# Attention mask added in PSUM, sink added on ScalarE, first three FFN weight pieces taken block by block

**Trace summary.** How to read it: one execution, slowest core, us unless ns; L and a number is a source line. 1 busy time by engine, 2 the same in 40 slices (tenths; PEclk the granted TensorE clock), 3 DMA queues, 4 the chain that set the end, 5 groups by cost and what they waited for, 6 DMA issues and landing times.

```text
span 7492.8 us, 96172 instructions; the slowest of 8 cores (7470.0 to 7492.8 us)
## 1 busy us (share of the span) xinstructions
PE 5690.9 (76%) x26272; PEld 2464.5 (33%) x26272; DVE 3140.6 (42%) x4623; ACT 1532.3 (20%) x2371; POOL 196.1 (3%) x373
## 2 busy tenths in 40 slices
PE   2996467796994787779969675669969767778796
PEld 1442122342441332334424331224424323333342
DVE  1125544323226666652232445452232366666413
ACT  1112122312113111131131212231131221111311
POOL 0000000000000000000000000000000000000000
PEclk9997557898996888889989875579979878888898
DMA  8222000342222342324422210004422123433121
GB/s 155 50 53 40 0 0 12 57 87 53 50 42 41 67 94 59 83 40 91 79 43 44 41 40 0 1 12 83 87 38 49 35 48 80 79 81 81 29 45 49
DMA packets 74041, 396.17 MB, mean 53 GB/s; under 512 B 8934, under 2 KB 12774, under 8 KB 37416
## 3 DMA queue, kind: packets, MB, share of 16 engines
q0 software_dynamic: 52112, 346.12, 25.0%
q1 hardware_dynamic: 21400, 43.91, 1.8%
HBM read 727.70 MB, written 8.39 MB: 98 GB/s over the span
## 4 chain that ended last, share of the span: by engine, by line
PE 66%; DVE 16%; DMA 6%; issue 6%; ACT 5%; DVEq 0%; SPq 0%; ACTq 0%; POOLq 0%; POOL 0%
PE ps L279 65%; DVE A L801 4%; DVE TMP L292 4%; DMA WR<-dft 4%; ACT H L288 2%; DVE LNA L584 2%; DVE LNB L309 1%; DMA WR<-adaw 1%; DMA TMP<-dec 1%; ACT X L288 1%; DVE A L799 1%; DVE LNA L309 1%; DVE A L809 1%; ACT ABSB L288 1%; PE ps L882 1%
## 5 line engine op out<-in xcount | busy, mean ns | idle before, releaser
L279 PE MATMUL ps<-H,WR 128*128 128x512 bf16 (+1 forms) x11168 | 2372.2, 373 | 507.5 <-ACT H L288 278.8
L279 PE MATMUL ps<-A,WR 128*128 128x512 bf16 x7232 | 1674.7, 389 | 96.2 <-DMA WR<-dft 45.8
L279 PEld LDWEIGHTS ps<-H,WR 128*128 128x128 bf16 x11168 | 1054.3, 99 | 1820.5 <-issue 653.2
L279 PEld LDWEIGHTS ps<-A,WR 128*128 128x128 bf16 x7232 | 715.7, 100 | 1080.8 <-issue 333.2
L292 DVE TENSOR_TENSOR A<-TMP,ps 128x512 bf16<-128x512 f32 x528 | 362.8, 688 | 1576.0 <-PE ps L279 1560.8
L279 PE MATMUL ps<-A 64*128 64x128 bf16 (+2 forms) x2000 | 497.1, 379 | 420.4 <-DVE A L809 357.0
L309 DVE SCALAR_TENSOR_TENSOR X<-X,TMP 128x512 f32<-128x512 f32 x288 | 199.5, 693 | 1144.7 <-ACT TMP L288 1144.6
L288 ACT ACTIVATE TMP<-ps 128x512 f32<-128x512 f32 x564 | 335.6, 596 | 1572.8 <-PE ps L279 1572.7
L288 ACT ACTIVATE TMP<-ps,MOD 128x512 f32<-128x512 f32 x288 | 197.9, 687 | 1450.4 <-PE ps L279 1450.4
L279 PEld LDWEIGHTS ps<-A 64*128 64x128 bf16 (+1 forms) x2000 | 173.9, 120 | 832.2 <-issue 831.9
L288 ACT ACTIVATE A<-ps 128x512 bf16<-128x512 f32 (+2 forms) x448 | 246.4, 554 | 942.8 <-PE ps L279 911.8
(11 more groups left out here) (86 smaller groups left out, 3069.5 us busy)
## 6 DMA issues: line engine op xcount, KB each, us to landing
WR<-w POOLq DMA_DIRECT2D x88, 1024.0 KB, 8.8
WR<-adaw POOLq DMA_DIRECT2D x72, 1024.0 KB, 8.8
WR<-dft POOLq DMA_DIRECT2D x64, 1024.0 KB, 9.4
WR<-w POOLq DMA_DIRECT2D x64, 704.0 KB, 6.6
WR<-hwin POOLq DMA_DIRECT2D x36, 1024.0 KB, 9.6
TMP<-dec SPq DMA_DIRECT2D x80, 256.0 KB, 2.8
WR<-wqkv POOLq DMA_DIRECT2D x12, 1024.0 KB, 9.3
X<-xT SPq DMA_DIRECT2D x8, 768.0 KB, 31.4
```

The source lines that it names most:

```text
L279: e.matmul(o, l, r, start=st, stop=sp), reads=[lhsT, rhs], writes=[ps_view])
```

**Starting point.**

| | before |
|---|---|
| time, median of 2 runs | 7492.92 us (7487.96 to 7497.88) |
| the profiled execution's own time | 7493.98 us |
| its span (core 1, the slowest) | 7492.8 us |
| spans of the 8 cores | 7470.0 to 7492.8 us |
| mean granted TensorE clock | 0.838 of full speed |
| TensorE matmul busy | 5690.9 us (76%) |
| VectorE busy | 3140.6 us (42%) |
| ScalarE busy | 1532.3 us (20%) |
| chain that ended last | TensorE 66%, VectorE 16%, DMA 6%, issue 6%, ScalarE 5% |
| one 1,024 KB weight load, issue to landing | 8.8 us |

**Task.**

```python
def swiglu(h, w1, w2):                    # D_MODEL 1024, D_FF 2816
    g, u = jnp.split(h @ w1, 2, axis=-1)
    return (jax.nn.silu(g) * u) @ w2

def attn_latent(...):                     # 16 heads of 64, 4 KV heads, WINDOW = BLOCK = 128
    ...
    valid = (jnp.abs(qi[:, None] - kj[None, :]) <= WINDOW) & (kj >= 0)[None] & (kj < L)[None]
    s_loc = jnp.einsum('bqkgd,bskd->bkgqs', qb, kb).astype(jnp.float32) * ATTN_SCALE
    s_loc = jnp.where(valid, s_loc, NEG_INF)
    s_ctx = jnp.einsum('bqkgd,bckd->bkgqc', qb, k_ctx).astype(jnp.float32) * ATTN_SCALE
    p = jax.nn.softmax(jnp.concatenate([s_loc, s_ctx, sink_logits(sink, B, BLOCK)], -1), axis=-1)
    ...
```

**Change tried.** The 0/1 mask that VectorE multiplied into the exponentials becomes a mask of 0 and -30000 that a matmul with the identity writes into the scores' PSUM bank, ahead of the four score matmuls, which add to it. The sum of denominator and sink moves from one VectorE operation to four ScalarE activations with a bias. In `ffn` the first three pieces of w1 are loaded together and run block by block, followed by three background pieces in a row; the other eight go as they did.

```diff
-        self.MASKS = self.sb("MASKS", 256, BF16, gran=256)
+        self.MASKS = self.sb("MASKS", 1024, BF16, gran=512)
+        self.IDB = self.sb("IDB", 128, BF16, gran=128)
...
     def ffn(self, li, s, w1_d, w2_d):
...
-        for pc in range(11):
+        def unit(base, pc, b):
+            for pr in range(2):
+                j = pc * 2 + pr
+                psg = self.ps_next()
+                psu = self.ps_next()
+                for half, ps in ((0, psg), (1, psu)):
+                    off = pr * 256 + half * 128
+                    for kc in range(KC):
+                        self.mm(ps.v(0, 512), self.WR.v(base + kc * 512 + off, base + kc * 512 + off + 128),
+                                self.H.v(kc * NTOK + b * TB, kc * NTOK + (b + 1) * TB), kc == 0, kc == KC - 1)
+                t = self.tmp_next()
+                self.act(t, psg.v(0, 512), AF.Silu)
+                self.tt(self.A.vb(j * NTOK + b * TB, j * NTOK + (b + 1) * TB), t, psu.v(0, 512), ALU.mult)
+
+        GP = NSLOTS
+        bases = [self.wload(w1_d[fi, pc], KC * 512) for pc in range(GP)]
+        for b in range(NB):
+            for pc in range(GP):
+                unit(bases[pc], pc, b)
+        self.bg(GP)
+        for pc in range(GP, 11):
             base = self.wload(w1_d[fi, pc], KC * 512)
             for b in range(NB):
...
+                unit(base, pc, b)
             self.bg()
...
+            if mask is not None:
+                self.mm(psS.v(0, 512), self.IDB.v(0, 128), self.MASKS.v(mask * 512, (mask + 1) * 512), True, False)
             for jj in range(4):
                 qv = A.vb(AQ + (qc0 + jj) * NTOK + qt * 128, AQ + (qc0 + jj) * NTOK + (qt + 1) * 128, p0, p1)
-                self.mm(psS.v(jj * 128, (jj + 1) * 128), kview, qv, True, True)
+                if mask is None:
+                    self.mm(psS.v(jj * 128, (jj + 1) * 128), kview, qv, True, True)
+                else:
+                    self.mm(psS.v(jj * 128, (jj + 1) * 128), kview, qv, False, jj == 3)
...
             self.act(pt, psS.v(0, 512), AF.Exp, scale=0.125)
-            if mask is not None:
-                mv = self.MASKS.v(mask * 128, (mask + 1) * 128)
-                pt3 = pt.ap.rearrange("p (h q) -> p h q", h=4)
-                m3 = mv.ap.unsqueeze(1).broadcast_to([128, 4, 128])
-                self.S.op("dve", lambda e, o=pt3, m3=m3: e.tensor_tensor(o, o, m3, ALU.mult),
-                          reads=[pt, mv], writes=[pt])
...
-        l3 = psL.v(0, 512, p0, p1).ap.rearrange("p (h q) -> p h q", h=4)
-        es = self.ESINK.v(g * 4, g * 4 + 4, p0, p1)
-        es3 = es.ap.unsqueeze(2).broadcast_to([64, 4, 128])
-        self.S.op("dve", lambda e, o=rt3, a=l3, b=es3: e.tensor_tensor(o, a, b, ALU.add),
-                  reads=[psL.v(0, 512), es], writes=[rt])
+        for hh in range(4):
+            rv = View(rt.ap[:, hh * 128:(hh + 1) * 128], rt.keys)
+            self.act(rv, psL.v(hh * 128, (hh + 1) * 128, p0, p1), AF.Identity,
+                     bias=self.ESINK.v(g * 4 + hh, g * 4 + hh + 1, p0, p1))
         self.S.op("dve", lambda e, o=rt.ap: e.reciprocal(o, o), reads=[rt], writes=[rt])
```

More of the change, by code:

```diff
@@ L326, in build @@
         rope_d = self.dram_in("rope", [128, 2048])
-        masks_d = self.dram_in("masks", [128, 256])
+        masks_d = self.dram_in("masks", [128, 1024])
         ident_d = self.dram_in("ident", [128, 128])
@@ L391, in build @@
         S.dma("sp", self.SINKB.v(0, 32), sinkb_d, slot="c5")
-        S.dma("pool", self.MASKS.v(0, 256), masks_d, slot="c6")
+        S.dma("pool", self.MASKS.v(0, 1024), masks_d, slot="c6")
+        S.dma("pool", self.IDB.v(0, 128), ident_d, slot="c11")
         S.op("dve", lambda e: e.memset(self.ONESK.h[:, :], 1.0), writes=[self.ONESK.v(0, 128)])
@@ L1109, in _layout_common @@
     qq = np.arange(128)[None, :]
-    out["masks"] = np.concatenate([(qq <= kk), (kk <= qq)], axis=1).astype(f)
+    m_lo = np.where(qq <= kk, 0.0, -30000.0)
+    m_hi = np.where(kk <= qq, 0.0, -30000.0)
+    out["masks"] = np.concatenate([np.tile(m_lo, (1, 4)), np.tile(m_hi, (1, 4))], axis=1).astype(f)
     out["ident"] = np.eye(128, dtype=f)
```

**Outcome.** Change in run time: +1.0%.

The changed kernel took 7579.94 us (median; 7577.95 to 7584.51) against 7492.92 us for the kernel before: 87 us or 1.2% longer. The ratio on record is 1.0103 (95% interval 1.0070 to 1.0137). It is a little lower than that of the medians: the means 7580.9 and 7503.4 us give it, and one run of the kernel before with 7538.59 us is in the second.

What follows compares the result with a forecast made beforehand. Attention was taken as bound by alternating TensorE steps at 1.2 GHz and VectorE's unit-end denominator, reciprocal and product. Attention -50 - 10 + 48 + 29 = +17 us, FFN loads +20: 7493 + 17 + 20 = 7530 us, range 7465 to 7570.

Steps and rivals of the forecast that it cites:

- the sink's term: Attention unit ends: four ScalarE activations instead of one operation, about 0.4 us longer at 36 of 48 ends, two layers: +29 us.
- the ends taken to be off the chain: Attention: only some 36 of 48 unit ends per layer were counted as adding time, through a shared PSUM bank or query-column dependency.
- The masks' term: Attention scores: multiply waits gone, -50 us, and denominator delay, -10 us, against 112 new matmuls, +48 us.
- the way to the other side: Attention: longer TensorE bursts lift clock 0.50 to 1.0, about 4 us off each of 24 unit pairs, about 7430 us; no separate chance.
- The regrouped FFN gains nothing: FFN layer norm: TensorE still stops after 32 matmuls, four PSUM banks, waiting 26.5 us for Silu; no gain.
- Weight loads back to back: Three FFNs with adaLN: four 8.8 us loads against about 30 us of matmuls, 7 us stall each, +20 us.

**Why the prediction missed, and by what.**

The main cause of the measured slowdown is the sink's add. As four ScalarE activations in place of one VectorE operation it alone made the kernel take 7585.04 us against 7497.25, and with it alone put back on VectorE the changed kernel took 7486.97 and 7489.73 us instead of 7579.94, the time of the kernel before. The prediction said slower, 7530 us with a range up to 7570; the direction was right, the size less than half of the measured 87 us. Point by point ("stage" is the time from the first to the last of a layer's 48 attention units; a unit's end is denominator, reciprocal and product behind its last matmuls):

- **The step that failed: the size of the sink's term.** It was put at 29 us: about 0.4 us more at each of 36 of 48 unit ends in two layers, from "about 0.26 us" for one small activation. Measured, it is 87 us in the two attention stages when it is the only change, and 82 us when it alone is put back. The number of ends was right: TensorE stalls at 35 of 48. Three things were left out. First, an activation with a bias read from memory takes 0.363 us, not 0.26; the 0.26 came from a row without a bias operand, and the kernel before has rows that price such an operand (596 ns without, 687 ns with, shown below). Second, the four don't run back to back: they start 0.455 us apart, because the scheduler makes each wait for the one before. So the end of a unit grew by 1.03 us (1.83 against 0.80 us up to the reciprocal), where 0.4 had been taken. Third, the ends taken to be off the chain were not free: with the sink's add alone changed, TensorE also waited 13.0 us for exponentials and 5.2 us more for the mask multiply. Of the 87 us, 68 are longer stalls at the 70 ends that stall and 18 are these. When one unsplit activation without the sink did the copy, the attention stages were 20 us faster than before in all, so neither ScalarE nor the crossing is to blame. Which of split, bias operand and waits weighs most was not run apart.
- **The masks' term was right in mechanism and, at the low clock, in size.** The prediction had 48 us of new matmuls against 60 us of waits gone (50 for the mask multiply, 10 at the unit ends), a gain of 12 us. With the masks alone changed, the waits for the multiply, 50.6 us, are gone, the stalls at the unit ends fell from 357.0 to 349.1 us, and the attention stages gain 32 us over two layers, 14 us of it where the clock stays low.
- **The clock was named as the way to the other side, and it came in part.** The prediction gave it as all or nothing, about 100 us, from 4 us for each of 24 pairs of units of five key tiles. The 4 us were right (8.8 against 10.99 us a unit, 4.4 a pair), but with the masks alone changed the clock rises from 1.2 to 2.4 GHz in some units only, at different places on each core, and gives 18 us. After a unit's end with its 5 us stall of TensorE it is low again. It rose in the changed kernel as well: the mean granted clock from the 17th to the 47th unit is 0.505 to 0.571 by core and layer, against 0.50 before on all, and the attention stages spread over 497.4 to 511.5 us.
- **The regrouped FFN gains nothing: right, and the trace agrees with the reason given.** The reason was that with four PSUM banks TensorE can run one unit of 32 matmuls ahead and then waits for the Silu activations, which stand behind the layer norm's on ScalarE. In the changed kernel the wait comes after 32 matmuls and is 27.2 us, against 26.5 before. FFNs without adaLN work are within 1 us of what they were.
- **Weight loads back to back: right, and somewhat too small.** Forecast were 7 us in each of three FFNs, 20 us in all (four loads of 8.8 us against 30 us of matmuls would make 5); measured were 10.8, 10.1 and 9.1, 30 us in all. In the FFN that was looked at TensorE waits 12.3 us for loads, in three waits, where it had none. With two of these loads left out all of it is gone, and the kernel took 7549.02 to 7557.92 us.

The sum as measured is 87 - 32 + 30 = 85 us by parts, and 50 + 30 = 80 us by the stages of the whole change. The prediction's was 29 - 12 + 20 = 37. The sink's term was 58 us too small, the FFN's 10, and the masks gained 20 us more than forecast, 18 of them by the clock.

Two rows of the kernel before that price an operand read from memory (`MOD`, a scale) at 0.09 us, in the columns of the groups above:

```profile
L288 ACT ACTIVATE TMP<-ps 128x512 f32<-128x512 f32 x564 | 335.6, 596 | 1572.8 <-PE ps L279 1572.7
L288 ACT ACTIVATE TMP<-ps,MOD 128x512 f32<-128x512 f32 x288 | 197.9, 687 | 1450.4 <-PE ps L279 1450.4
```

The Trainium skill ("ScalarE: Activation LUTs", What ACT_TABLE_LOAD costs) puts an activation at 186 ns and 0.833 ns for each element, with about 93 ns more for each pointer operand. By that, an estimate for 128 elements with a pointer bias is 386 ns, and the trace has 363 ns; for 512 elements without one it is 613 ns, and the trace has 591. The same section says that neighbours overlap by about 93 ns. The trace agrees where no activation waits for its neighbour: the layer norm's, of 0.80 us, start 0.705 us apart. The four of the sink do wait, and don't overlap: 0.455 us from start to start for 0.363 us of work.

**What to carry to other kernels.**

Before moving an operation from one engine to another, price it in the form it will have there: number of instructions, each with its fixed part and its pointer operands, and whether the scheduler lets neighbours follow without a wait; a split in four can cost more than the engine change saves. Look at whether the operation lies between the last matmul of a unit and the next one; there a microsecond counts once per unit. Relief for an engine that is busy for 42% is worth the waits that end with it: of VectorE's 113 us of work that went away, the 50.6 us that TensorE had waited for the mask multiply counted. When loads are grouped so that all slots fall free together, count the loads that must land in a row before the next large matmul piece.

**What the runs showed of the hardware.**

- The granted clock in attention changes with little. In the kernel before it was 0.50 on every core in the units of five key tiles, and the attention stage of a layer agreed within 0.2 us over the 8 cores. With one more 512-column matmul in two of five steps, and no wait for the mask multiply (the two weren't run apart), it rose in places that differ by core, and the stage times spread over 452 to 473 us.
- One ScalarE activation copies 64x512 from PSUM in 0.59 us, less than VectorE's 0.69 us for the add, while four of 64x128 with a bias take 1.73 us with the waits between them. A scale read from memory adds 0.09 us to an activation of 128x512 (596 to 687 ns).
- A unit's reciprocal of 64x512 is 3.35 us on VectorE against 0.69 us for an add or product of the same shape. It is the longest link at every unit's end, and no part of the change touched it.
